# Sample's outer products on ScalarE, an unpadded C for one product with the decays, and the gates' product moved ahead of other work

### What is the reference?

```python
def gla_recurrence(q, k, v, log_a, S0):          # per token: S_t = diag(a_t) S_{t-1} + k_t^T v_t, o_t = q_t S_t
def ssd_recurrence(x, dt, A, Bh, Ch, h0):        # h_t = exp(dt_t A) h_{t-1} + dt_t x_t B_t^T, y_t = h_t C_t
...
    hn = rmsnorm(x, norm_g)
    proj = hn @ w_in
    q, k, v, g, a_lr, z, xbc, dt_raw, gate_a, gate_b = jnp.split(proj, _split_points(PROJ_SIZES), axis=-1)
...
    o, S_new = gla_recurrence(qh, kh, vh, log_a, S0.astype(f32))
    o = rmsnorm(o, gla_norm_g.reshape(GLA_HEADS, GLA_DV)).reshape(Bsz, L, GLA_V)
    o = (o * jax.nn.silu(g.astype(f32))).astype(x.dtype)

    xbc_c, buf_new = causal_conv(xbc, buf, conv_w, conv_b)
    xbc_c = jax.nn.silu(xbc_c.astype(f32))
    xs, Bm, Cm = jnp.split(xbc_c, [SSD_INNER, SSD_INNER + SSD_GROUPS * SSD_STATE], axis=-1)
    dt = jax.nn.softplus(dt_raw.astype(f32) + dt_bias.astype(f32))
...
    y, h_new = ssd_recurrence(xs_h, dt, A, Bh, Ch, h0.astype(f32))
    y = y + d_skip.astype(f32)[:, None] * xs_h
    y = y.reshape(Bsz, L, SSD_INNER) * jax.nn.silu(z.astype(f32))
    y = rmsnorm(y.reshape(Bsz, L, SSD_GROUPS, SSD_INNER // SSD_GROUPS),
                ssd_norm_g.reshape(SSD_GROUPS, SSD_INNER // SSD_GROUPS)).reshape(Bsz, L, SSD_INNER).astype(x.dtype)

    merged = jax.nn.sigmoid(gate_a) * (o @ w_br_gla) + jax.nn.sigmoid(gate_b) * (y @ w_br_ssd)
    out = x + merged @ w_out
```

### What was edited?

Three things are changed. The outer products of the sample's state update (`prod`) are made on ACT, in four or eight activations with a scale per partition, instead of by one GpSimd product. C after the convolution is written a second time without padding (`CT`, by one more SiLU on ACT; its buffer replaces `sqj`, and the squares write into `og` and `yg`, with one more wait each), so that DVE makes `CsT` in one product over 128 partitions instead of two over 64. DVE's `gate_mul` of the even steps moves: in steps 0 and 4 ahead of `CsT`, in steps 2 and 6 ahead of the update of the SSD state and of the product of `yx` with z's SiLU; in stage 8 it stays. Unchanged lines are cut at "...".

```diff
@@ -222,7 +222,7 @@
         yg = sb("yg", [128, 512], BF16)
-        sqj = sb("sqj", [128, 512], BF16)
+        CT = [sb("CT%d" % i, [128, SC], BF16) for i in range(2)]
         ogT = sb("ogT", [128, 2, 4, SC], BF16)
@@ -275,7 +275,7 @@
         conv = sig("conv", keys=[(s, cc, w) for s in SS for c0 in (0, 2, 4) for w in range(3) for cc in (c0, c0 + 1)])
-        csil = sig("csil", SS, range(7))
+        csil = sig("csil", SS, range(8))
         carry = sig("carry", SS)
@@ -310,8 +310,8 @@
                                                   "ysq", "tha0", "tha1", "thb0", "thb1", "fsq"]])
-        p_pool = sig("p_pool", keys=[("kv", j) for j in range(8)] + [("xB", 0), ("HC", 0), ("xB", 1), ("om",), ("or",), ("HC", 1), ("xB", 2), ("HC", 2)]
-                     + [(n, j) for j in range(3, 8) for n in ("xB", "HC")]
+        p_prod = sig("p_prod", keys=[(n, j) for n in ("kv", "xB") for j in range(8)])
+        p_pool = sig("p_pool", keys=[("HC", 0), ("om",), ("or",)] + [("HC", j) for j in range(1, 8)]
                      + [(n,) for n in ("ym", "yr", "mrg0", "mrg1", "fm", "fr")])
@@ -657,7 +657,7 @@
                 b = take("bx", c)
-                e.wait_ge(*csil.at(s, 6))
+                e.wait_ge(*csil.at(s, 7))
                 for cc in range(4):
@@ -826,7 +826,7 @@
                 elif s:
-                    e.wait_ge(*csil.at(s - 1, 6))
+                    e.wait_ge(*csil.at(s - 1, 7))
                 act(cacc[cc % 2][:, :], bank_of[("cv", s, cc)][:, 0:SC], AF.Identity, scale=cw(3, cc), bias=cb[:, cc:cc + 1]).then_inc(*cvb.up(s, cc))
@@ -840,6 +840,7 @@
                         act(Cpad[pb][pr, g, :], cacc[1][pr, :], AF.Silu).then_inc(*csil.up(s, 5 + g))
+                    act(CT[pb][:, :], cacc[1][:, :], AF.Silu).then_inc(*csil.up(s, 7))
 
@@ -948,6 +949,21 @@
 
+                ps = pieces(p)
+                if i % 2 == 0 and i // 2 < len(ps):
+                    k, j = ps[i // 2]
+                    if i == 0:
+                        e.wait_ge(*kqd.at(p, 3))
+                        e.wait_ge(*(e_q1.at(0) if p < 4 else p_dve.at("xdt")))
+                    else:
+                        e.wait_ge(*p_dve.at("Gu" if k == "G" else "Hr", j - 1))
+                    if k == "G":
+                        for r in range(4):
+                            ins = act(prod[:, r * 128:(r + 1) * 128], v1, AF.Identity, scale=k1[:, 4 * j + r:4 * j + r + 1])
+                    else:
+                        for r in range(8):
+                            ins = act(prod[:, r * 64:(r + 1) * 64], B2, AF.Identity, scale=xdt2[:, 8 * j + r:8 * j + r + 1])
+                    ins.then_inc(*p_prod.up("kv" if k == "G" else "xB", j))
                 if (p, i) == (0, 1):
@@ -1024,8 +1040,9 @@
                             e.wait_ge(*orst.at(c - 1, "mean"))
+                            e.wait_ge(*ogt.at(c - 1))
                         for h in range(4):
-                            ins = act(sqj[:, h * 128:(h + 1) * 128], b[:, h * 128:(h + 1) * 128], AF.Square, accum_out=ss[:, 8 + h:9 + h])
+                            ins = act(og[:, h * 128:(h + 1) * 128], b[:, h * 128:(h + 1) * 128], AF.Square, accum_out=ss[:, 8 + h:9 + h])
                         ins.then_inc(*osq.up(c))
@@ -1048,8 +1065,9 @@
                             e.wait_ge(*yrst.at(c - 1, "mean"))
+                            e.wait_ge(*ygt.at(c - 1))
                         for g in range(2):
-                            ins = act(sqj[:, g * 256:(g + 1) * 256], yx[:, g * 256:(g + 1) * 256], AF.Square, accum_out=ss[:, 12 + g:13 + g])
+                            ins = act(yg[:, g * 256:(g + 1) * 256], yx[:, g * 256:(g + 1) * 256], AF.Square, accum_out=ss[:, 12 + g:13 + g])
                         ins.then_inc(*ysq.up(c))
@@ -1216,7 +1234,7 @@
                 e.wait_ge(*s_ld[j % 3 % 2].at(*k))
-                e.wait_ge(*p_pool.at("kv", j))
+                e.wait_ge(*p_prod.at("kv", j))
                 for r in range(4):
@@ -1233,7 +1251,7 @@
                 e.wait_ge(*s_ld[j % 3 % 2].at(*k))
-                e.wait_ge(*p_pool.at("xB", j))
+                e.wait_ge(*p_prod.at("xB", j))
                 stt(H, H, dtA2[:, 1:2], prod, ALU.mult, ALU.add).then_inc(*p_dve.up("Hu", j))
@@ -1354,11 +1372,10 @@
                                mask_bf[:, :].unsqueeze(1).broadcast_to([128, 4, 128]), ALU.mult).then_inc(*amd.up(c))
+                            if p:
+                                gate_mul(p, i)
                             e.wait_ge(*ecu.at(c, 1))
-                            for g in range(2):
-                                pr = slice(64 * g, 64 * g + 64)
-                                ins = tt(CsT[pr, :, :], ecum[ci][pr, :, :], Cpad[s % 2][pr, g, sl].unsqueeze(1).broadcast_to([64, 4, 128]), ALU.mult)
-                            ins.then_inc(*csd.up(c))
+                            tt(CsT[:, :, :], ecum[ci], CT[s % 2][:, sl].unsqueeze(1).broadcast_to([128, 4, 128]), ALU.mult).then_inc(*csd.up(c))
                         elif i % 4 == 1:
@@ -1409,7 +1428,7 @@
                             ins.then_inc(*ygd.up(c))
-                    if 1 <= p <= NSC:
+                    if p == NSC or p and i % 2:
                         gate_mul(p, i)
@@ -1487,19 +1506,6 @@
                 ps = pieces(p)
-                if i % 2 == 0 and i // 2 < len(ps):
-                    k, j = ps[i // 2]
-                    if i == 0:
-                        e.wait_ge(*kqd.at(p, 3))
-                        e.wait_ge(*(e_q1.at(0) if p < 4 else p_dve.at("xdt")))
-                    else:
-                        e.wait_ge(*p_dve.at("Gu" if k == "G" else "Hr", j - 1))
-                    if k == "G":
-                        e.tensor_tensor(out=prod.rearrange("p (d e) -> p d e", d=4), in0=k1[:, 4 * j:4 * j + 4].unsqueeze(2).broadcast_to([128, 4, 128]),
-                                        in1=v1.unsqueeze(1).broadcast_to([128, 4, 128]), op=ALU.mult).then_inc(*p_pool.up("kv", j))
-                    else:
-                        e.tensor_tensor(out=prod.rearrange("p (q n) -> p q n", q=8), in0=xdt2[:, 8 * j:8 * j + 8].unsqueeze(2).broadcast_to([128, 8, 64]),
-                                        in1=B2.unsqueeze(1).broadcast_to([128, 8, 64]), op=ALU.mult).then_inc(*p_pool.up("xB", j))
                 if i % 2 and i // 2 < len(ps) and p >= 4:
```

### Where does the old version spend its time?

The page is one execution under the profiler, slowest core; times in us unless marked ns, Lnnn a source line. Parts: engine busy times, 40 slices in busy tenths (PEclk is TensorE's granted clock), DMA queues, the critical chain, the costliest instruction groups (busy, mean ns, idle before and its releaser), DMA issues.

```text
span 693.3 us, 14261 instructions; the slowest of 8 cores (688.9 to 693.3 us)
## 1 busy us (share of the span) xinstructions
PE 551.1 (79%) x4329; PEld 396.8 (57%) x4375; DVE 447.8 (65%) x997; ACT 356.4 (51%) x861; POOL 161.6 (23%) x244
## 2 busy tenths in 40 slices
PE   2548593797779794997969995989599889898993
PEld 1346261675546673665746773767367666665571
DVE  4436355668747885777747894698577956755324
ACT  3567345564466355564566556555646654533221
POOL 4201200522300331022200441035202420231222
PEclk9959795799969996998979997999799989999999
DMA  9999995211012201130012211231111200102301
GB/s 172 148 184 158 167 162 92 57 37 41 22 62 90 79 31 34 51 147 17 24 61 95 77 31 46 92 102 38 46 48 78 78 16 1 62 4 78 122 1 64
DMA packets 30505, 50.49 MB, mean 73 GB/s; under 512 B 5946, under 2 KB 17821, under 8 KB 30432
## 3 DMA queue, kind: packets, MB, share of 16 engines
q0 software_dynamic: 15664, 14.21, 15.9%
q1 hardware_dynamic: 14768, 35.38, 15.5%
HBM read 50.63 MB, written 13.26 MB: 92 GB/s over the span
## 4 chain that ended last, share of the span: by engine, by line
PE 51%; issue 13%; DVE 13%; DMA 10%; ACT 8%; POOL 4%; DVEq 1%; ACTq 0%; POOLq 0%
PE pb L454 47%; DMA w_in_bf<-w_in 10%; DVE yx L1091 3%; DVE og L1099 2%; DVE caccs L1099 2%; ACT xn L793 2%; PE pt L477 1%; ACT caccs L793 1%; DVE yx L1096 1%; ACT sqj L793 1%; POOL mrgT L1528 1%; ACT L793 1%; DVE smp L1099 1%; DVE ebn L1099 1%; DVE tg L1099 1%
## 5 line engine op out<-in xcount | busy, mean ns | idle before, releaser
L454 PE MATMUL pb<-xnT,w_in_bf 128*128 128x256 bf16 (+1 forms) x1728 | 218.1, 280 | 23.7 <-DVE ygT L1099 8.1
L454 PEld LDWEIGHTS pb<-xnT,w_in_bf 128*128 128x128 bf16 (+1 forms) x1728 | 170.3, 100 | 60.3 <-issue 30.2
L454 PE MATMUL pb<-w_in_bf,xnT 128*128 128x512 bf16 (+1 forms) x480 | 89.2, 324 | 11.8 <-ACT tg L793 9.5
L1528 POOL TENSOR_TENSOR mrgT<-tg 128x256 bf16<-128x256 f32 x64 | 51.0, 797 | 144.3 <-DVE tg L1099 138.5
L1099 DVE SCALAR_TENSOR_TENSOR caccs<-xbc_raw,prm,caccs 128x256 f32<-128x256 f32 x144 | 62.7, 491 | 23.6 <-ACT caccs L793 23.5
L793 ACT ACTIVATE tg<-pb 128x512 f32<-128x512 f32 x64 | 38.1, 595 | 63.0 <-PE pb L454 46.1
L454 PE MATMUL pb<-wout,mrgT 128*128 128x512 bf16 x242 | 65.8, 434 | 4.4 <-issue 2.1
L454 PEld LDWEIGHTS pb<-w_in_bf,xnT 128*128 128x128 bf16 x512 | 40.4, 99 | 47.9 <-issue 13.9
L1099 DVE SCALAR_TENSOR_TENSOR tg<-tg,pb 128x512 f32<-128x512 f32 x64 | 43.8, 684 | 32.5 <-PE pb L454 28.6
L1091 DVE TENSOR_TENSOR xnT<-pt,prm 128x1024 bf16<-128x1024 bf16 x16 | 19.6, 1223 | 50.2 <-PE pt L477 50.1
L454 PEld LDWEIGHTS pb<-wout,mrgT 128*128 128x128 bf16 x256 | 27.3, 109 | 41.0 <-issue 21.3
(11 more groups left out here) (219 smaller groups left out, 1007.1 us busy)
## 6 DMA issues: line engine op xcount, KB each, us to landing
xb<-xp SPq DMA_DIRECT2D x32, 512.0 KB, 4.2
yp<-xb SPq DMA_DIRECT2D x16, 512.0 KB, 2.9
w_in_bf<-w_in POOLq DMA_DIRECT2D x7, 1024.0 KB, 41.8
wout<-w_out POOLq DMA_DIRECT2D x2, 1024.0 KB, 38.6
w_in_bf<-w_in POOLq DMA_DIRECT2D x2, 768.0 KB, 15.4
ebn<-sgla SPq DMA_DIRECT2D x5, 256.0 KB
glas<-ebn SPq DMA_DIRECT2D x5, 256.0 KB
ebn<-sssm SPq DMA_DIRECT2D x5, 256.0 KB
```

What stands on the lines that cost most here:

```text
L454: return e.matmul(out, lhsT=lhsT, rhs=rhs, start=start, stop=stop)
L1528: e.tensor_tensor(out=mrgT[:, i, :], in0=tg[:, 0, :], in1=tg[:, 1, :], op=ALU.add).then_inc(*mrg.up(p - 1, i))
```

### How fast was the old version?

| | before |
|---|---|
| time, median of 3 (lowest, highest) | 695.19 us (694.92, 695.5) |
| the profiled execution: its time, span of its slowest core | 695.18 us, 693.3 us |
| spans of all cores | 688.9 to 693.3 us |
| busy: TensorE (PE), VectorE (DVE), ScalarE (ACT), GpSimd (POOL) | 551.1, 447.8, 356.4, 161.6 us |
| busy in 410 to 480 us (70 us): PE, DVE, ACT, POOL | 59.5, 52.0, 41.3, 17.8 us |
| DVE CsT<-ecums,Cpad, 64x512 | x32, median 0.682 us |
| DVE tg<-tg,pb (gate_mul), 128x512 | x64, mean 0.684 us |
| ACT sqj<-pb, 128x128 (square of one head) | mean 0.286 us |
| ACT Cpad<-caccs, 64x256 (SiLU of half of C) | x16, median 0.416 us |
| POOL ebn<-smp, 128x512 (SSD outer product), 200 to 600 us | x8, mean 1.267 us |

### What did the forecast say?

From stage 1 on TensorE was taken to bound the kernel inside a stage, idle mainly at stage ends. The terms 4 + 2 + 1 - 4 gave +3 us, so 698 us, between 690 and 703.

### What happened to the run time?

The kernel now needs 2.1% more time.

The changed kernel took 710.07 us (median of 4 runs, 709.54 to 711.95) against 695.35 us for the kernel before, run beside it: 14.7 us slower, a ratio of 1.0208 with a 95% interval of 1.0176 to 1.024. The prediction was 698 us, between 690 and 703.

The account below looks back on a forecast made before the run.

Parts of the forecast that it names:

- The chain of waits: Inside stages, TensorE's first wait (DVE) goes, but the tanh, waiting for GpSimd's merge behind the rstd, comes 0.6 to 0.7 us later.
- The cost of the move: Later tanh paid twice in stages 4 to 6, +4 us, and at ends of stages 3 and 7, +2 us.
- The gain of 4 us in stages 1 and 2: Stages 1 and 2, where DVE is nearly always busy: 1.5 to 2 us saved a stage, -4 us.
- ACT's outer products, allowed at 1 us: On ACT, four of about 0.3 us or eight smaller, mostly falling into idle time ahead of the tanh: +1 us.
- The saved pass of CsT and the shorter yg: On DVE, one of two CsT passes saved, 0.69 us of 1.38 per chunk; yg 0.87 us instead of 1.65.

### Why was the prediction right in its direction and wrong in its size?

The main cause of the loss of 14.7 us (695.35 to 710.07) is DVE's gates' product of steps 2 and 6, moved ahead of the product of yx with z. It delays ACT's square of yx, GpSimd's rstd behind it, and GpSimd's merge, which stands behind that rstd in program order although its own input has long been ready; ACT's next tanh waits for the merge and TensorE for the tanh. (In stage 5 of the changed kernel ACT's outer products, ahead of the tanh in its order, end another 0.7 us behind the merge.) With that move alone the kernel took 705.7 us, 9.9 us more than before; with it alone put back the changed kernel took 698.77 us, 11.3 us less. With that move alone kept and the merge put ahead of the rstd, the time was 696.65 us, that of before.

The steps of the prediction that failed are two terms of its sum. It set +4 and +2 us for the move (the second with the added SiLU of C), +1 for ACT's outer products and -4 for DVE's shorter work in stages 1 and 2. The move measured +9.9 us, and everything else in the change together +3.0 where the sum had -3. The two, measured apart, make 12.9 of the 14.7 us.

- **The chain of waits: right.** The prediction said that the early product would remove TensorE's wait for DVE and that the tanh would come 0.6 to 0.7 us later, because the merge stands behind the rstd. In stage 5 the square starts 3.45 us behind DVE's og instead of 2.80, so 0.65 us later. Over the span TensorE waits 7.4 us less for the gates' product and 20.5 us more for the tanh.
- **The cost of the move: mis-sized.** The prediction took 4 us for stages 4 to 6 and 2 us for the ends of stages 3 and 7. The move alone measured 9.9 us. In its trace stages 4 and 5 grew by 1.5 and 2.1 us where the forecast had 1.3 each, and stage 1 by 1.2 us where it had 0.7. A part left out is the clock. In the changed kernel, behind a wait of 2.65 us the granted clock was 0.50, and eight matmuls took 3.30 us instead of 1.89. The same happened at the end of stage 7: TensorE waited 4.33 us instead of 2.93, and the work from there to the second output projection of the stage, with no wait inside it, then took 11.40 us instead of 8.63, with the clock at 0.50 from 645.8 to 650 us.

Timeline of PE at that place, in the kernel before:

```profile
633.59 0.38 PE L749 MATMUL pt<-ident_bf,og 128*128 128x128 bf16 x4 [2.93 <-DVE xn L1314]
...
634.34 1.47 PE L454 MATMUL pb<-ident_f,xbc_raw 128*4 128x128 f32 x12
...
642.22 3.63 PE L454 MATMUL pb<-wout,mrgT 128*128 128x512 bf16 x16
```

and in the changed kernel:

```profile
645.79 0.59 PE L749 MATMUL pt<-ident_bf,og 128*128 128x128 bf16 x4 [4.33 <-DVE xn L1332]
...
647.16 2.72 PE L454 MATMUL pb<-ident_f,xbc_raw 128*4 128x128 f32 x12
...
657.19 3.63 PE L454 MATMUL pb<-wout,mrgT 128*128 128x512 bf16 x16
```

The twelve matmuls on `xbc_raw` took 2.72 us instead of 1.47: the same work at half the clock. The Trainium skill, TensorE: Matmul & The Clock Gate, Part 1, says that the clock has two levels, 1.2 and 2.4 GHz, and goes by how busy the engine has been; the traces agree (0.50 right behind the wait of 4.33 us, 1.00 from 652 us on, with TensorE busy all the while). A fall does not follow each wait: behind 2.65 us in stage 6 the eight matmuls took 1.89 us.

- **The gain of 4 us in stages 1 and 2: it did not come.** The prediction took DVE's shorter work there as time. By the starts of TensorE's transposes of xn, which open a stage, stage 1 went from 69.5 to 70.6 us and stage 2 from 80.3 to 80.0 us. At the end of stage 1 the wait for DVE shrank from 2.07 to 0.81 us and the wait for the tanh behind it grew from 1.74 to 3.66 us. With the moved product put back and the rest of the change kept, the two stages took 69.5 and 80.0 us, so even without the move DVE's shorter work gave at most 0.3 us. This term alone is 4.8 us of the 12.1 us between forecast and result (1.1 - 0.3 against -4).
- **ACT's outer products, allowed at 1 us: near.** Alone they cost about 2 us (697.69 us, ratio 1.0036). In the changed kernel, taking them back gave 0.8 us, no difference that these runs can tell (709.32 against 710.07): the late merge then holds the tanh nearly as long (TensorE's wait in stage 5 was 2.24 us instead of 2.65). With the merge moved out of the way they bind: the wait in stage 5 stays at 2.62 us, and the changed kernel only comes down to 705.74 us. The two delays run side by side, so they hardly add, and removing one shows only what the other leaves.
- **The saved pass of CsT and the shorter yg: real, and without a gain in time.** DVE's busy time fell from 447.8 to 426.4 us. All of the change but the move costs 3 us (698.77 us against 695.79 beside it). TensorE's longest waits inside a stage end on ACT's tanh, not on one of the DVE products that became shorter.

By the same marks stage 3 went from 77.0 to 78.7 us, stage 4 from 73.5 to 77.7, stage 5 from 72.8 to 76.5, and the time from stage 6's start to the end grew by 5.1 us: most of the loss lies where the forecast had put it, at about twice its size.

What stays open: the changed kernel without the outer products on ACT took 709.32 us and the move alone 705.7, so C unpadded and the product moved in steps 0 and 4 seem to cost some 3.6 us on top of the move, though without it the whole rest costs 3. They were not run apart. How much of the 14.7 us is clock was not isolated either; in the profiled executions TensorE's listed waits grew by 11.6 us in the mean of the eight cores (4 to 21), against 16.1 us of span, and whether the rest is all clock was not tried. The merge ahead of the rstd in the kernel before, without the move, was not run either.

### What carries over to other kernels?

Before an instruction is moved ahead of another on one engine, follow what the overtaken one releases on every engine, through their fixed orders: here the early result was useless because its reader (the merge) stood behind an instruction that waited for the overtaken work. Move the reader too, or leave both. A busy time that falls by 21 us says nothing; look at which wait ends last, and expect a shortened wait to reappear at the next one in line, at times with a lower clock behind it.

### What did the runs show of the hardware?

DVE's bf16 products with two SBUF inputs are slowed by a GpSimd product that runs beside them, and the slowing moves with GpSimd's work. For each tile: duration in ns, min/median/max. Before:

```profile
L1091 DVE TENSOR_TENSOR decay<-decay,scm x32: 410/694/1261, 65.0 to 621.5; 128x512 bf16<-128x512 bf16 x32
L1091 DVE TENSOR_TENSOR xw<-xdt,decay x16: 673/684/905, 64.2 to 620.3; 128x512 bf16<-128x512 bf16 x16
```

After:

```profile
L1109 DVE TENSOR_TENSOR decay<-decay,scm x32: 417/422/427, 65.8 to 632.3; 128x512 bf16<-128x512 bf16 x32
L1109 DVE TENSOR_TENSOR xw<-xdt,decay x16: 673/1214/1220, 64.9 to 631.1; 128x512 bf16<-128x512 bf16 x16
```

With the outer products alone taken from GpSimd, the decay products took 422 ns in the median instead of 694, yg's products 350 instead of 601, and `xw` stayed at 684. In the changed kernel the early gates' product of steps 0 and 4 also lets the merge run just beside the product for `xw`, which took 1214 ns instead of 684, and 1216 with the outer products put back on GpSimd (in stage 5 the merge ran from 461.16 to 462.14 us and `xw` from 461.47 to 462.69). The Trainium skill, GPSIMD Engine Reference, Key points, says that GpSimd shares its SBUF interfaces with VectorE and contends with instructions of two SBUF inputs, among others; these rows agree.

Short activations are dear: eight of 128x64 took 2.03 us on ACT for what GpSimd did in 1.1 to 1.7 us as one product of 128x512.
